# Gate columns of an mLSTM projection with the weights stationary, and its gate arithmetic one or two slots later

### What does this kernel compute?

```python
def mlstm_mixer(h, w_in, b_i, b_f, conv_w, conv_b, head_norm_w, w_out):
    proj = h @ w_in                      # h is the normed input, 256 x 1024
    qk = proj[..., :1024]
    v = proj[..., 1024:2048]
    o_pre = proj[..., 2048:3072]
    gates = proj[..., 3072:]             # 4 input gates, 4 forget gates
    qk = silu(causal_depthwise_conv(qk, conv_w, conv_b))
    i_pre = gates[..., :4] + b_i
    log_f = log_sigmoid(gates[..., 4:] + b_f)
    ht = mlstm_chunkwise(q, k, v, i_pre, log_f)   # cumulated log_f, running maxima, exp
    ...
```

### What does the change do?

The eight gate columns become the rows of the product: a stretch of 128 weight columns, whose first eight are the gates', is stationary, and all 256 tokens move. ScalarE copies the eight rows of 256 tokens out of PSUM, and two transposes turn them back into two tiles of 128 tokens by eight. VectorE then applies the norm's scale and the bias in one operation for each tile. The gates' turn stands behind the last unit of `mq`, and the slots of the cumulated sum, the spreads, the maxima, the arguments and the exponentials move one or two on.

```diff
--- before.py
+++ after.py
@@ -144,7 +144,7 @@
     mlp(0, w["mlp_w1"][0], w["mlp_w2"][0])
     swap_pairs()
     ml = w["mlstm_w_in"]
-    group("gate", ml, 3 * D, 2 * ML_H, "x2", DC, 2, 0, per=8, last=0)
+    group("gate", ml, 3 * D, 2 * ML_H, "x2", DC, 1, 0, per=8, last=0)
     group("mq", ml, 0, HALF, "x2", DC, 2, 0, last=DC - 2)
     chunks("gate", 0, DC)
     chunks("mq", DC - 2, DC)
@@ -226,6 +226,7 @@
             order.extend([(f"a{kind}{h + j}", 1 if kind == "p" else 2, 0 if kind == "p" else 1) for j in range(2)])
     split("x1", pairs)
     split("x2", pairs)
+    order.append(("gateT", 0, 1))
     for b in range(4):
         order.append((f"conv{b}", 2, 1))
     for h in range(ML_H):
@@ -379,12 +380,14 @@
             y_hi = sb("y_hi", [DC, S], F32R, scope=ph)
             y_lo = sb("y_lo", [DC, S], F32R, scope=ph)
             gate_b = sb("gate_b", [2 * ML_H], scope=ph)
-            ml_g = sb("ml_g", [14, TT, ML_H], scope=ph)
-            (g_fz, g_nfz, g_abs, g_exp, g_ln, g_lf, g_i, g_F, g_g, g_max, g_max2, g_nm, g_em, g_den) = (
-                ml_g[:, i, :, :] for i in range(14))
+            gate_in = sb("gate_in", [TT, 2 * ML_H], scope=ph)
+            gate_rows = sb("gate_rows", [S], scope=ph)
+            ml_g = sb("ml_g", [12, TT, ML_H], scope=ph)
+            (g_nfz, g_abs, g_exp, g_ln, g_lf, g_F, g_g, g_max, g_max2, g_nm, g_em, g_den) = (
+                ml_g[:, i, :, :] for i in range(12))
+            g_i, g_fz = gate_in[:, :, 0:ML_H], gate_in[:, :, ML_H:]
             ml_r = sb("ml_r", [8, TT, ML_H], scope=ph)
             (r_abs, r_dmax, r_dinv, r_ss, r_t, r_ms, r_r, r_sc) = (ml_r[:, i, :, :] for i in range(8))
-            gate_in = sb("gate_in", [TT, 2 * ML_H], scope=ph)
 
 
         ph = ctx
@@ -990,11 +993,32 @@
                 pe.matmul(bank[:, 0:ML_V + 1], ml_s[:, h, TALL], ml_v[:, 1, h, :], start=False, stop=True)\
                     .then_inc(turn_filled, 1)
 
+            def gate_dense():
+
+                k = groups["gate"]["units"][0][0]
+                out, slot = open_pair("gate")[:, 0, 0:S], k % RING
+                pe.wait_ge(lo_ready, k + 1)
+                for c in range(DC):
+                    wait_source("x2", c)
+                    cols = slice(c * 2 * ML_H, c * 2 * ML_H + P)
+                    pe.matmul(out, w_hi[:, slot, cols], a_hi[:, c, :], start=c == 0, stop=False)
+                    pe.matmul(out, w_lo[:, slot, cols], a_hi[:, c, :], start=False, stop=False)
+                    last = pe.matmul(out, w_hi[:, slot, cols], a_lo[:, c, :], start=False, stop=c == DC - 1)
+                last.then_inc(unit_used, 1)
+
+            def gate_turn():
+
+                pe.wait_ge(group_act, groups["gate"]["act_end"])
+                bank, n = open_turn("gateT"), 2 * ML_H
+                for tt in range(TT):
+                    last = pe.transpose(bank[:, tt * n:(tt + 1) * n], gate_rows[0:n, tt * P:(tt + 1) * P], ident[0:n, 0:n])
+                last.then_inc(turn_filled, 1)
+
             dense("mq", {0: lambda: (x_turn(2, 4), x_turn(2, 6))}, slice(0, 3))
-            dense("gate")
-            dense("mq", None, slice(3, 4))
-            dense("mk", {0: cumulate, 1: lambda: spread(0), 2: lambda: conv_turn(0), 3: lambda: conv_turn(1)})
-            dense("mv0", {0: lambda: spread(1), 1: lambda: conv_turn(2), 3: lambda: conv_turn(3)})
+            gate_dense()
+            dense("mq", {3: gate_turn}, slice(3, 4))
+            dense("mk", {1: cumulate, 2: lambda: conv_turn(0), 3: lambda: (spread(0), conv_turn(1))})
+            dense("mv0", {1: lambda: conv_turn(2), 2: lambda: spread(1), 3: lambda: conv_turn(3)})
             dense("mv1")
             dense("mo0", {0: lambda: ml_score(0), 1: lambda: ml_score(1), 2: lambda: (ml_score(2), ml_value(0)),
                           3: lambda: (ml_score(3), ml_value(1))})
@@ -1374,8 +1398,8 @@
             dense("mq", {0: lambda: (split_turn("x2.4"), split_turn("x2.6")), 2: lambda: x_squares(2)},
                   slice(0, 3), AHEAD_0)
             dense("gate")
-            act.wait_ge(rstd_ready, 3)
-            empty("gate", [gate_in[:, tt, :] for tt in range(TT)], scales=row_norm(2))
+            wait_group(act, "gate")
+            act.activation(gate_rows[0:2 * ML_H, :], group_ps("gate")[0:2 * ML_H, 0, 0:S], ACT.Copy).then_inc(group_act, 1)
 
             def gate_log():
 
@@ -1419,11 +1443,12 @@
                     square_sum(turn_bank(name)[:, 0:ML_V], r_ss[:, tt, h:h + 1], slice(0, ML_V), turn_act,
                                turn[name]["act_end"])
 
-            dense("mq", {3: gate_log}, slice(3, 4))
+            dense("mq", None, slice(3, 4))
+            act.wait_ge(rstd_ready, 3)
             empty("mq", [ml_qk[:, 0, tt, :] for tt in range(TT)], scales=row_norm(2))
-            dense("mk", {2: lambda: convolve(0), 3: lambda: convolve(1)})
+            dense("mk", {0: gate_log, 2: lambda: convolve(0), 3: lambda: convolve(1)})
             empty("mk", [ml_qk[:, 1, tt, :] for tt in range(TT)], scales=row_norm(2))
-            dense("mv0", {1: lambda: (convolve(2), weights()), 3: lambda: (convolve(3), silu(0), silu(1))})
+            dense("mv0", {1: lambda: convolve(2), 3: lambda: (convolve(3), weights(), silu(0), silu(1))})
             act.wait_ge(ml_ones, 1)
             half_v = lambda n: [ml_v[:, tt, 2 * n:2 * n + 2, 0:ML_V] for tt in range(TT)]
             empty("mv0", half_v(0), scales=row_norm(2))
@@ -1882,11 +1907,15 @@
 
             def ml_gates():
 
-                dve.wait_ge(group_act, groups["gate"]["act_end"])
+                wait_turn(dve, "gateT")
+                dve.wait_ge(rstd_ready, 3)
                 dve.wait_ge(ml_loaded, 32)
-                mark(dve.tensor_tensor(g_i, gate_in[:, :, 0:ML_H], spread_to(gate_b[:, 0:ML_H], 1, [TT, ML_H]), ALU.add))
-                mark(dve.tensor_tensor(g_fz, gate_in[:, :, ML_H:], spread_to(gate_b[:, ML_H:], 1, [TT, ML_H]), ALU.add))
-                own()
+                n = 2 * ML_H
+                for tt in range(TT):
+                    last = dve.scalar_tensor_tensor(gate_in[:, tt, :], turn_bank("gateT")[:, tt * n:(tt + 1) * n],
+                                                    rstd[:, 2, tt:tt + 1], gate_b[:, :], ALU.mult, ALU.add)
+                last.then_inc(turn_dve, 1)
+                dve.wait_ge(turn_dve, turn["gateT"]["dve_end"])
                 mark(dve.tensor_scalar(g_nfz, g_fz, -1.0, None, ALU.mult))
                 own()
                 dve.tensor_tensor(g_abs, g_fz, g_nfz, ALU.max).then_inc(ml_abs, 1)
@@ -2000,10 +2029,10 @@
 
             dense("mq", {0: lambda: (split_turn("x2.4"), split_turn("x2.6"))}, slice(0, 3), AHEAD_0)
             dense("gate")
-            ml_gates()
-            dense("mq", {3: ml_log_forget}, slice(3, 4))
-            dense("mk", {0: ml_cumulated, 1: ml_maxima, 2: lambda: convolve(0), 3: lambda: convolve(1)})
-            dense("mv0", {0: ml_arguments, 1: lambda: convolve(2), 3: lambda: convolve(3)})
+            dense("mq", {3: ml_gates}, slice(3, 4))
+            dense("mk", {0: ml_log_forget, 1: ml_cumulated, 2: lambda: convolve(0),
+                         3: lambda: (ml_maxima(), convolve(1))})
+            dense("mv0", {1: lambda: convolve(2), 2: ml_arguments, 3: lambda: convolve(3)})
             dense("mv1")
             dense("mo0", {n: (lambda n=n: ml_weigh(n)) for n in range(4)})
             dense("mo1", {0: lambda: ml_denominators(0), 1: lambda: (ml_finish(0), ml_denominators(1)),
```

### Where does the old version spend its time?

The page is one execution under the profiler, slowest core; times in us unless marked ns, Lnnn a source line. Parts: engine busy times, 40 slices in busy tenths (PEclk is TensorE's granted clock), DMA queues, the critical chain, the costliest instruction groups (busy, mean ns, idle before and its releaser), DMA issues.

```text
span 1208.1 us, 15885 instructions
## 1 busy us (share of the span) xinstructions
PE 1170.8 (97%) x5722; PEld 965.5 (80%) x5722; DVE 748.1 (62%) x1003; ACT 628.5 (52%) x970; POOL 63.5 (5%) x77
## 2 busy tenths in 40 slices
PE   6999999999999999999989999998999999999997
PEld 4778788888878878888877887777888877888886
DVE  4687656646585665656568778444645666556564
ACT  5587545435457654435455455565744454444443
POOL 2001000000000100000030042000000000000000
PEclk9999999999999999999999999999999999999999
DMA  8743455555456455555565555423665645555542
GB/s 248 257 145 122 156 177 190 191 191 189 143 141 172 150 181 191 188 182 187 168 190 182 168 162 157 139 88 88 174 182 184 190 150 176 190 191 191 191 160 85
DMA packets 95122, 205.60 MB, mean 170 GB/s; under 512 B 7805, under 2 KB 10149, under 8 KB 95072
## 3 DMA queue, kind: packets, MB, share of 16 engines
q1 hardware_dynamic: 93216, 199.61, 51.9%
q0 software_dynamic: 1696, 5.26, 1.5%
q10 hardware_dynamic: 160, 0.07, 0.0%
HBM read 203.86 MB, written 2.63 MB: 171 GB/s over the span
## 4 chain that ended last, share of the span: by engine, by line
PE 89%; DVE 3%; DMA 3%; ACT 3%; SPq 1%; issue 1%; POOL 0%; ACTq 0%
PE pair L697 16%; PE pair L699 16%; PE pair L698 16%; PE turn_ps L794 7%; PE pair L794 7%; PE turn_ps L796 4%; PE score L699 4%; PE score L697 4%; PE score L698 4%; PE pair L796 4%; PE turn_ps L725 3%; DMA raw<-in_w_in 1%; DVE w_lo L1625 1%; DMA raw<-in_attn_w_in 1%; SPq L644 1%
## 5 line engine op out<-in xcount | busy, mean ns | idle before, releaser
L1625 DVE TENSOR_TENSOR w_lo<-raw,w_hi 128x1024 fp32r<-128x1024 f32 (+2 forms) x381 | 457.6, 1224 | 199.5 <-ACT w_hi L1190 193.9
L1190 ACT ACTIVATE w_hi<-raw 128x1024 fp32r<-128x1024 f32 (+2 forms) x381 | 391.4, 1048 | 229.1 <-DMA raw<-in_mlp_w 63.2
L697 PE MATMUL pair<-w_hi,a_both 128*128 128x512 f32 (+3 forms) x560 | 226.1, 404 | 5.1 <-ACT lat_sb L1235 4.1
L699 PE MATMUL pair<-w_hi,a_both 128*128 128x512 f32 (+3 forms) x560 | 217.1, 388 | 0.0
L698 PE MATMUL pair<-w_lo,a_both 128*128 128x512 f32 (+3 forms) x560 | 216.5, 387 | 0.0
L794 PE MATMUL pair<-a_both,w_hi 128*128 128x512 f32 x384 | 143.5, 398 | 1.6 <-DVE up_sum L1671 1.6
L794 PE MATMUL turn_ps<-a_both,w_hi 128*128 128x512 f32 x384 | 142.6, 396 | 2.0 <-DVE p_lo L1641 2.0
L697 PEld LDWEIGHTS pair<-w_hi,a_both 128*128 128x128 f32 x560 | 107.1, 191 | 28.8 <-ACT lat_sb L1235 4.4
L699 PEld LDWEIGHTS pair<-w_hi,a_both 128*128 128x128 f32 x560 | 106.7, 191 | 21.8
L698 PEld LDWEIGHTS pair<-w_lo,a_both 128*128 128x128 f32 x560 | 107.3, 192 | 19.9 <-issue 1.2
L796 PE MATMUL pair<-a_both,w_lo 128*128 128x256 f32 x384 | 107.6, 280 | 0.0
(11 more groups left out here) (358 smaller groups left out, 1629.5 us busy)
## 6 DMA issues: line engine op xcount, KB each, us to landing
raw<-in_mlp_w SPq DMA_DIRECT2D x128, 512.0 KB, 3.3
raw<-in_w_in SPq DMA_DIRECT2D x64, 512.0 KB, 3.7
raw<-in_w_up SPq DMA_DIRECT2D x32, 512.0 KB, 3.5
raw<-in_w_down SPq DMA_DIRECT2D x32, 512.0 KB, 3.2
raw<-in_attn_w_in SPq DMA_DIRECT2D x24, 512.0 KB, 7.0
raw<-in_mlstm_w_in SPq DMA_DIRECT2D x24, 512.0 KB, 3.8
raw<-in_w_br SPq DMA_DIRECT2D x16, 512.0 KB, 3.7
raw<-in_attn_w_out SPq DMA_DIRECT2D x8, 512.0 KB, 3.7
```

Source lines behind the costliest of these rows:

```text
L697: pe.matmul(o, hi, whi, start=start, stop=False)
L699: return pe.matmul(o, lo, whi, start=False, stop=stop)
L1190: act.activation(w_hi[:, k % RING, 0:n], raw[:, k % RING, 0:n], ACT.Copy).then_inc(hi_ready, 1)
L1625: dve.tensor_tensor(w_lo[:, k % RING, 0:n], raw[:, k % RING, 0:n], w_hi[:, k % RING, 0:n], ALU.subtract).then_inc(lo_ready, 1)
```

### How fast was the old version?

| what | value |
|---|---|
| median of three runs | 1214.57 us |
| the profiled execution, time | 1209.92 us |
| the profiled execution, span | 1208.1 us |
| TensorE matmul busy | 1170.8 us, 97% |
| VectorE busy | 748.1 us, 62% |
| ScalarE busy | 628.5 us, 52% |
| granted clock, mean | 0.993 |
| DMA, mean | 170 GB/s |
| chain that ended last, TensorE's share | 89% |

### Faster or slower?

Run time stayed within half a per cent, down by 0.44%.

The changed kernel takes 1207.25 us (median of 17 executions, 1203.85 to 1212.49); the kernel before, measured beside it, takes 1212.63 us (17 executions, 1209.68 to 1218.45). The ratio is 0.9956 with a 95% interval from 0.9941 to 0.997: faster by 0.44%, about 5.3 us of 1212.63 (3.6 to 7.2 by the interval).

What follows compares the result with a forecast made beforehand. TensorE was taken to bound this stretch: 2.76 + 1.44 - 0.3 = 3.9 us for matmuls, clock and transposes, with 0.3 us taken off for the slack. It predicted 1211.0 us, with a range from 1209.3 to 1213.6 us.

Steps and rivals of the forecast that it cites:

- The matmuls: Gate stage: 24 matmuls of 256 columns at about 0.115 us replace 48 of eight columns at 0.115 us, gaining 2.76 us.
- The transposes: Behind the gate product: the two turning transposes cost about 0.3 us, judged from four tiny matmuls taking 0.58 us.
- The clock: Unit after the gate window: 12 wide matmuls take 2.76 us, not 4.20, gaining 1.44 us if no clock dip remains.
- The slack: Ahead of the first score matmul: 4.1 us of slack falls to a few tenths; up to 1.5 us loss possible.
- the deduction: Ahead of the first score matmul: 0.3 us taken off the gain for a possible loss of up to 1.5 us.
- The base: Whole kernel before: starting time of 1214.57 us, the median of three executions, from which 1211.0 us was forecast.

### Why the prediction had the right direction and too small a gain

**The main cause.** The gate product as eight moving columns did not only cost its matmuls: it let the granted clock fall, and that cost more on average than the profile of before shows, and a different amount in each of two profiles. Four stage times, from the first gate matmul to the first matmul of `mk`, show the split:

| kernel | gate stage, us | unit behind it, us | sum | granted clock |
|---|---|---|---|---|
| eight columns moving, profile of before | 5.52 | 4.20 | 9.72 | 0.96, 0.65 |
| eight columns moving, with the slots of the change | 7.75 | 5.18 | 12.93 | 0.67, 0.51 |
| 192 columns moving, still 48 matmuls | 5.33 | 2.76 | 8.09 | 1.00, 1.00 |
| weights stationary, 24 matmuls of 256 tokens | 2.85 | 3.07 | 5.92 | 1.00, 1.00 |

The new form of the product brings 8.09 - 5.92 = 2.17 us. The clock brings 9.72 - 8.09 = 1.63 us in one profile and 12.93 - 8.09 = 4.84 us in the other, so the stage gives between 3.8 and 7.0 us by these two. The measured 5.3 us (3.6 to 7.2) lie between. The timed executions agree that the clock cost more than 1.63 us on average: with 192 columns moving in place of eight, and nothing else changed, the kernel took 0.9962 of its time (0.9944 to 0.998), about 4.6 us less (2.4 to 6.8). And the granted clock over the whole span, on the mean of all timed executions, is 0.990 for the two kernels with eight moving columns (34 and 12 executions) and 0.993 for the three without that ran on the same chip (12, 12 and 11). An estimate from this: 0.003 of 1213 us of full speed is 3.6 us. It counts the whole span, and in some executions the clock also fell at places that the change does not touch (from 828 to 860 us its mean is 0.95 in one profile of the changed kernel and 1.00 in the other).

**The matmuls: right.** The prediction took 48 small matmuls at 0.115 us against 24 of 256 columns at 0.115 us, a gain of 2.76 us. They took 2.85 us, a gain of 2.67 us against the profile of before, of which 0.19 us (5.52 - 5.33) was the clock's. With 192 columns in place of eight the 48 matmuls took 5.33 us, so it was not the columns that set the 0.11 us of each. The Trainium skill, "TensorE: Matmul & The Clock Gate", section "LDWEIGHTS (loading the stationary operand)", puts a weight load, in ns, at its stationary columns over 1.2, by estimate 107 ns for 128; by that the 0.11 us is the load's time. The runs agree at full clock (5.33 us for 48). At the lower clock, in the kernel with the slots alone moved, the small matmuls were 0.21 us apart, so there the measurement differs from that figure, and decides.

**The transposes: right, near enough.** The prediction estimated them at 0.3 us from a row of small matmuls that took 0.58 us. They measured 0.53 - 0.23 = 0.30 us, and 0.41 us with the slower start of the matmul behind them.

**The clock: right in kind, mis-sized.** This is the step that failed. The prediction read the unit behind the gate stage, 4.20 us where 12 wide matmuls need 2.76, and put the clock at 1.44 us. It took the cost in one execution for the cost on average. Keeping the clock up by 192 moving columns, with the 48 matmuls left, was worth about 4.6 us (2.4 to 6.8), so the term of 1.44 us was too small. The execution that it was read from was a cheap draw, which was bad luck. That it was faster than the three timed ones could be seen: it took 1209.92 us, 4.7 us less than their median. Its mean clock of 0.993 is reached by only one of 34 other executions of the same kernel, whose mean is 0.990. TensorE was busy throughout the gate stage in both profiles, and the clock fell to the lower level of 1.2 GHz at another place in each: at the last three small matmuls in the profile of before, after about half of the 48 when the slots alone were moved. In the second case half of the stage itself ran at 0.21 us each. The lower level lasted 3.29 us in the first and 10.10 us in the second; half of that, 1.6 and 5.1 us, is about what the clock cost (1.63 and 4.84 us). The same page of the Trainium skill, in its Part 1, says of a kernel's start that the same kernel shows different counts of slow matmuls from run to run. Here the place is the middle of a kernel, and the two profiles of the same product, in two kernels, differ likewise: 3 slow matmuls of the 48 in one, about 25 in the other.

**The slack: right in direction, and the deduction unneeded.** The prediction saw the slack ahead of the first score (the time between the end of the last SiLU and the score that needs it) shrink from 4.1 us to a few tenths and took 0.3 us off. It shrank to 1.00 us and TensorE did not wait: 41.62 us from `mk` to the score, 41.60 before. With the new product and the slots left where they were, TensorE waits 1.39 us at the first spread, 2.1 us are lost between `mk` and the first score, and the kernel takes 1210.09 us against 1207.82 for the whole change. In these profiles it was the moved slots that kept about 2 us of the gain; the intervals of the two ratios overlap, so the times alone do not show it. With the old product the moved slots brought no gain that can be told (ratio 0.9995, 0.9972 to 1.0017).

**The base: too few executions.** The forecast of 1211.0 us was 3.6 us below 1214.57, the median of three. Over 17 executions, those three among them, the kernel before has 1212.63: the first three were slow ones by chance. So 1.94 us of the 3.75 us by which the forecast missed lie in the starting number. The other 1.8 us are the larger gain: 5.38 between the medians, 3.57 forecast.

**What stays open.** How often the clock falls early and how often late was not counted: two profiles of the old product show two places. Why it fell at a different place in each is not shown. The whole change, measured twice, gave 0.9956 and 0.9949; how much of the distance between these two and the 0.9962 of the 192 columns is the 2.17 us of the product cannot be told from the ratios alone, only from the stage times. Added up, 4.6 us for the clock and 2.17 us for the product make 6.8 us, more than the 5.3 and 6.2 us measured for the whole change, though within both intervals.

### What carries over to other kernels?

A stretch of narrow matmuls costs TensorE twice: in its count, at 0.11 us each for eight columns as for 192, and in the granted clock, which fell in both profiles with eight columns moving although the profile shows no idle time of the engine. Make the small dimension the stationary one, or, if the form must stay, move more columns than are wanted: 192 in place of eight cost no time here and kept the clock, which was worth 1.63 us against one profile, 4.84 us against another, and about 4.6 us (2.4 to 6.8) over the timed executions. Where a clock loss stands in a profile, take it as one draw, compare the profiled execution's time and mean clock with those of the other executions, look at a second profile, and widen the range on the side of the larger gain.

### What was not expected of the hardware?

The clock fell in a stretch in which the profile shows TensorE busy all the time (7.75 of 7.75 us), with matmuls of eight columns; with 192 columns at the same pace (5.33 us for 48) it held at 1.00. And the lower clock stretched matmuls of eight columns as much as those of 512: 0.21 us in place of 0.11, and 0.43 in place of 0.23.
